# Feed-forward of four transformer blocks: up projection by seven block products, down projection a pair of chunks at a time

## What was changed

The two weight tiles of a pair, each cut into its first and last four input chunks, form a 2 x 2 block matrix (a11 and a12 from the gate tile, a21 and a22 from the up tile). The normed inputs form another: first and last four chunks, first and second half of the tokens. For 20 of the 22 pairs the four blocks of the result come from seven block products, in Winograd's form of Strassen's scheme: VectorE adds up four sums of weight blocks (s1 to s4) for each pair and four sums of input blocks (t1 to t4) once in a stage, and joins the seven products in seven steps on 256 or 384 columns. The first two pairs are plain, in halves of the tokens. Operands are 512 wide now, in six slots of high and low. The down projection no longer waits for 11 chunks: after each pair, half of the down units of the phase (two hidden chunks) before are made, each unit adding two chunks in PSUM and then to `h`; a down tile in the ring holds both chunks of a phase. The ring has five slots of 1024. The side tiles come through a ring of two slots, issued by ScalarE, and TensorE takes them one at a time, two in each pair. Loops over pairs are written out.

```diff
-SLOT = HALF * P
+RING_SLOTS = 5
+RING_FLOATS = 5632
...
-    return [late] + [part for w in ("ada1", "ada2", "ada3") for h in range(2) for part in (
-        ("first", 1, [(s % SIDE, io[w], 0, 24 * h + s) for s in range(4)]),
-        ("up", HALF // 2, [(s % SIDE, io[w], 4, 24 * h + 4 + s) for s in range(4)]))]
+    return [late] + [("side", 1, [(s % 2, io[w], 0, s) for s in range(48)]) for w in ("ada1", "ada2", "ada3")]
...
+    def accumulate(self, pe, tile):
+        side = self.k.side
+        group, j = divmod(tile, 4)
+        if tile == 0:
+            pe.wait_ge(self.products.vec_ready, 1)
+        elif j == 0:
+            pe.wait_ge(self.acc_read, group)
+        slot = side.wait(pe, 0, tile)
+        for b in range(2):
+            mm = self.products.product(pe, self.acc, 2 * j + b, side.ring[:, slot, 512 * b:512 * b + 512])
+        side.done(mm, tile)
...
+PLAIN = 2
+PHASES = FC // 2
...
+    def values(self, name, c):
+        h, n = self.half, self.tokens
+        if name in ("t1", "t2", "t3"):
+            j = int(name[1]) - 1
+            return tuple(x[:, j, c, :] for x in self.k.cross)
+        row, cols = {"b11": (c, slice(0, h)), "t4": (c, slice(h, n)), "b21": (c + 4, slice(0, h)), "b22": (c + 4, slice(h, n))}[name]
+        return tuple(x[:, row, cols] for x in self.k.hn)
...
+    def cross(self, dve, c):
+        h, upper, lower = self.half, self.sq[:, 2 * (c % 2), :], self.sq[:, 2 * (c % 2) + 1, :]
+        t1, t2, t3 = (self.k.cross_raw[:, j, c, :] for j in range(3))
+        if c < 2:
+            dve.wait_ge(self.low_pool, c + 2)
+        for row, dst in ((c, upper), (c + 4, lower)):
+            for a, b, s in spans(self.tokens):
+                dve.scalar_tensor_tensor(out=dst[:, a:b], in0=self.k.h[:, row, a:b], scalar=self.gains[:, row, s:s + 1],
+                                         in1=self.root[:, a:b], op0=ALU.mult, op1=ALU.mult)
+        dve.drain()
+        for a, b, s in self.second_half():
+            if s:
+                dve.scalar_tensor_tensor(out=t1[:, a - h:b - h], in0=upper[:, a:b], scalar=self.context_shifts[:, c:c + 1],
+                                         in1=upper[:, a - h:b - h], op0=ALU.add, op1=ALU.subtract)
+            else:
+                dve.tensor_tensor(t1[:, a - h:b - h], upper[:, a:b], upper[:, a - h:b - h], ALU.subtract)
+        for a, b, s in self.second_half():
+            dve.scalar_tensor_tensor(out=t3[:, a - h:b - h], in0=lower[:, a:b], scalar=self.step_shifts[:, c, s:s + 1],
+                                     in1=upper[:, a:b], op0=ALU.add, op1=ALU.subtract)
+        dve.drain()
+        for a, b, s in self.second_half():
+            dve.scalar_tensor_tensor(out=t2[:, a - h:b - h], in0=lower[:, a:b], scalar=self.shifts[:, c + 4, s:s + 1],
+                                     in1=t1[:, a - h:b - h], op0=ALU.add, op1=ALU.subtract)
+        dve.drain()
+        dve.scalar_tensor_tensor(out=self.fourth[:, c, :], in0=lower[:, 0:h], scalar=self.shifts[:, c + 4, 0:1],
+                                 in1=t2, op0=ALU.add, op1=ALU.subtract).then_inc(self.crossed, 1)
+        dve.drain()
+    def high_cross(self, act, c):
+        act.wait_ge(self.crossed, c + 1)
+        act.activation(self.k.cross[0][:, :, c, :], self.k.cross_raw[:, :, c, :], ACT.Copy).then_inc(self.cross_high, 1)
...
+    def add_first_two(self, dve, n):
+        self.wait_raw(dve, "a11", n)
+        self.wait_raw(dve, "a22", n)
+        if n > PLAIN:
+            dve.wait_ge(self.low_ready, OPERAND_AT["s3", n - 1] + 1)
+        dve.tensor_tensor(self.sums[:, 0, :], self.raw("a21", n), self.raw("a22", n), ALU.add).then_inc(self.sums_ready, 1)
+        dve.drain()
+        dve.tensor_tensor(self.sums[:, 1, :], self.sums[:, 0, :], self.raw("a11", n), ALU.subtract).then_inc(self.sums_ready, 1)
+    def add_last_two(self, dve, n):
+        dve.tensor_tensor(self.sums[:, 2, :], self.raw("a11", n), self.raw("a21", n), ALU.subtract).then_inc(self.sums_ready, 1)
+        if n > PLAIN:
+            dve.wait_ge(self.low_ready, OPERAND_AT["s4", n - 1] + 1)
+        dve.drain()
+        dve.tensor_tensor(self.sums[:, 3, :], self.raw("a12", n), self.sums[:, 1, :], ALU.subtract).then_inc(self.sums_ready, 1)
...
+            def product(name, n, values):
+                p = PRODUCT_AT[name, n]
+                if p < 4:
+                    pe.wait_ge(gated if p < 2 else multiplied, PLAIN)
                 else:
-                    norm.tensor(pe)
-                    early_products(k, pe, norm, split, [(0, GATE, tokens), (1, UPR, tokens)])
-                    if next_c:
-                        sm.accumulate(pe, 0, 0)
-                feed.at, side.at = up, side_base + 2 * h + 1
-                with pe.Fori(0, HALF // 2) as i:
-                    for p in range(2):
-                        chunk(i, p, 2 * i + (p + 1))
-                feed.at = down
-                pe.wait_ge(hid_low_ready, HALF * (h + 1) - 1)
-                pe.wait_ge(y_free, 8 * h + 1)
-                slot = split.wait(pe, 0, 0)
-                for c in range(HALF):
-                    if c == HALF - 1:
-                        pe.wait_ge(hid_low_ready, HALF * (h + 1))
-                    for a, b, _ in spans(tokens):
-                        mm = split.products_of(pe, GATE[:, a:b], (split.high[:, slot, c * P:(c + 1) * P], split.low[:, slot, c * P:(c + 1) * P]),
-                                               (hid[0][:, c, a:b], hid[1][:, c, a:b]), c == 0, c == HALF - 1)
-                mm.then_inc(split.products, 1)
-                for n in range(1, DOWN):
-                    pe.wait_ge(y_free, 8 * h + n + 1)
-                    tile_products(k, pe, n // 4, n % 4, region(k, n % 2, tokens), hid, tokens, split, chunks=range(HALF))
-                    if h:
-                        sums.tensor(pe, n - 1)
-                if h:
-                    sums.tensor(pe, DOWN - 1)
-            feed.at, side.at = base, side_base
+                    before, m = PRODUCTS[p - 4]
+                    if before == "a11":
+                        pe.wait_ge(s1_ready, m - PLAIN + 1)
+                    else:
+                        wait_taken(pe, before, m)
+                slot = operands.wait(pe, OPERAND_AT[name, n])
+                dst = bank(name, n)
+                for c in range(4):
+                    cols = slice(c * P, (c + 1) * P)
+                    high, low = operands.high[:, slot, cols], operands.low[:, slot, cols]
+                    vh, vl = norm.values(values, c)
+                    pe.matmul(dst, high, vh, start=c == 0, stop=False)
+                    pe.matmul(dst, high, vl, start=False, stop=False)
+                    mm = pe.matmul(dst, low, vh, start=False, stop=c == 3)
+                mm.then_inc(operands.products, 1)
+            def unit_products(phase, u, chunks):
+                t, a, b = unit_columns(u)
+                dst = unit_bank(phase, u, b - a)
+                for i in chunks:
+                    entry, at = down_operand(phase, t, i)
+                    slot = operands.wait(pe, OPERAND_AT["down", entry])
+                    high, low = operands.high[:, slot, at:at + P], operands.low[:, slot, at:at + P]
+                    values = [hidden(2 * phase + i, x)[:, a:b] for x in range(2)]
+                    pe.matmul(dst, high, values[0], start=i == 0, stop=False)
+                    pe.matmul(dst, high, values[1], start=False, stop=False)
+                    mm = pe.matmul(dst, low, values[0], start=False, stop=i == 1)
+                    if ends_operand(phase, u) and (i == 1 or phase == PHASES - 1):
+                        mm.then_inc(operands.products, 1)
+                    elif i == 1:
+                        mm.then_inc(unit_done, 1)
...
+            norm.tensor(pe)
+            opening()
+            for n in range(1, PLAIN):
+                plain(n)
+            product("a11", PLAIN, "b11")
+            product("a12", PLAIN, "b21")
+            pe.wait_ge(norm.cross_low, 4)
+            for n in range(PLAIN, FC):
+                product("s2", n, "t2")
+                product("s1", n, "t1")
+                product("s3", n, "t3")
+                if next_c:
+                    sm.accumulate(pe, 4 + 2 * n)
+                if n < FC - 1:
+                    product("a11", n + 1, "b11")
+                    product("a12", n + 1, "b21")
+                if n == PLAIN:
+                    pe.wait_ge(norm.fourth_low, 1)
+                product("a22", n, "t4")
+                product("s4", n, "b22")
+                if next_c:
+                    sm.accumulate(pe, 5 + 2 * n)
+                if n == PLAIN:
+                    pe.wait_ge(norm.root_free, 1)
+                down(n // 2 - 1, units_of(n))
+            if next_c:
+                pe.wait_ge(sm.acc_read, sm.GROUPS)
+            down(PHASES - 1, range(PER))
...
+            for n in range(PLAIN, FC):
+                following("s2", n)
+                put_hidden(n - 1)
```

(230 more changed lines are left out.)

436 lines of the change are left out of this document (277 added, 159 removed).

## The program it belongs to

```python
def swiglu(h, w_in, w_out):
    g, u = jnp.split(h @ w_in, 2, axis=-1)
    return (jax.nn.silu(g) * u) @ w_out

def swiglu_2(h, w1, w3, w2):
    return (jax.nn.silu(h @ w1) * (h @ w3)) @ w2
...
h = h + g2 * swiglu(modulate(h, norm2_g[l], sh2, sc2), ffn_w_in[l], ffn_w_out[l])
...
mod = jax.nn.silu(c) @ ada_w[i] + ada_b[i]
h = x * (1.0 + sc_f) + sh_f
x = layer_norm(ALPHA * x + g_f * swiglu_2(h, ffn_w1[i], ffn_w3[i], ffn_w2[i]), ln_g[i, 1], ln_b[i, 1])
```

## Baseline

| | us |
|---|---|
| time, median of 3 runs | 4067.51 (4053.13 to 4079.05) |
| the profiled execution | 4054.95 |
| its span in the profile | 4052.3 |
| TensorE busy | 3794.8 (94%) |
| VectorE busy | 1373.0 (34%) |
| ScalarE busy | 1249.8 (31%) |
| GpSimd busy | 1260.1 (31%) |
| mean granted TensorE clock | 0.951 of full speed |

### Its profile

The page is one execution under the profiler, slowest core; times in us unless marked ns, Lnnn a source line. Parts: engine busy times, 40 slices in busy tenths (PEclk is TensorE's granted clock), DMA queues, the critical chain, the costliest instruction groups (busy, mean ns, idle before and its releaser), DMA issues. The chain is left out here.

```text
span 4052.3 us, 76771 instructions
## 1 busy us (share of the span) xinstructions
PE 3794.8 (94%) x32494; PEld 3138.7 (77%) x32494; DVE 1373.0 (34%) x2758; ACT 1249.8 (31%) x2182; POOL 1260.1 (31%) x658
## 2 busy tenths in 40 slices
PE   6998999999899999989799999989999989989997
PEld 5877788888777677768698888768888868667785
DVE  3345211111444211175557775251111150643111
ACT  3234311121346322232234443231112142643222
POOL 2201222222334343332233432122222223634442
PEclk8999999999999999999879999999999989999998
DMA  4232232332200434332201100133233112012221
GB/s 175 69 107 100 89 124 89 111 107 83 74 5 32 160 136 166 135 108 107 82 21 30 28 22 24 63 120 110 77 114 130 52 52 74 23 48 86 96 85 71
DMA packets 118121, 342.82 MB, mean 85 GB/s; under 512 B 33103, under 2 KB 39759, under 8 KB 117455
## 3 DMA queue, kind: packets, MB, share of 16 engines
q1 hardware_dynamic: 117839, 338.73, 24.1%
HBM read 323.88 MB, written 16.93 MB: 84 GB/s over the span
## 5 line engine op out<-in xcount | busy, mean ns | idle before, releaser
L204 POOL TENSOR_TENSOR feed_low<-ring,feed_high 128x1024 fp32r<-128x1024 f32 (+1 forms) x236 | 620.5, 2629 | 1324.1 <-ACT feed_high L197 1292.1
L221 PE MATMUL ps<-hn_high,feed_high 128*128 128x512 f32 x2016 | 717.7, 356 | 9.3 <-DVE h L1231 5.1
L221 PE MATMUL ps<-hn_low,feed_high 128*128 128x512 f32 x2016 | 714.4, 354 | 0.0
L221 PE MATMUL ps<-hn_high,feed_low 128*128 128x512 f32 x2016 | 713.2, 354 | 0.0
L221 PEld LDWEIGHTS ps<-hn_high,feed_high 128*128 128x128 f32 x2016 | 381.1, 189 | 91.2 <-issue 24.6
L221 PEld LDWEIGHTS ps<-hn_high,feed_low 128*128 128x128 f32 x2016 | 381.0, 189 | 53.4
L221 PEld LDWEIGHTS ps<-hn_low,feed_high 128*128 128x128 f32 x2016 | 381.2, 189 | 51.4
L1400 DVE TENSOR_TENSOR ps<-feed_gate,ps 128x768 f32<-128x768 f32 (+1 forms) x88 | 73.0, 829 | 969.2 <-PE ps L221 949.2
L197 ACT ACTIVATE feed_high<-ring 128x1024 fp32r<-128x1024 f32 (+1 forms) x240 | 272.7, 1138 | 365.8 <-PE ps L221 365.7
L221 PE MATMUL ps<-feed_hid_high,feed_high 128*128 128x512 f32 (+1 forms) x1056 | 379.7, 360 | 0.0
L221 PE MATMUL ps<-feed_hid_high,feed_low 128*128 128x512 f32 (+1 forms) x1056 | 376.7, 357 | 0.0
(11 more groups left out here) (592 smaller groups left out, 7429.3 us busy)
## 6 DMA issues: line engine op xcount, KB each, us to landing
feed_side_ring<-in_ada SPq DMA_DIRECT2D x144, 512.0 KB, 5.7
ring<-in_ffn_g SPq DMA_DIRECT2D x88, 512.0 KB, 3.5
ring<-in_ffn_u SPq DMA_DIRECT2D x88, 512.0 KB, 3.5
ring<-in_ffn_d SPq DMA_DIRECT2D x64, 704.0 KB, 4.1
diff_side_ring<-in_ada SPq DMA_DIRECT2D x32, 512.0 KB, 4.2
ring<-in_od_in SPq DMA_DIRECT2D x24, 512.0 KB, 3.4
ring<-in_ev_in SPq DMA_DIRECT2D x23, 512.0 KB, 4.3
ring<-in_even_in SPq DMA_DIRECT2D x20, 512.0 KB, 3.8
```

The source lines that it names most:

```text
L204: pool.tensor_tensor(self.low[:, j % self.slots, 0:w], feed.ring[:, slot, 0:w], self.high[:, j % self.slots, 0:w].bitcast(F32), ALU.subtra ...
L221: mm = pe.matmul(dst, weights[a], values[b], start=first and n == 0, stop=last and n == 2)
```

## Measured

Slower: a run takes 2.2% more time than it did.

The changed kernel took 4150.61 us (median of four launches) against 4060.32 us for the kernel before: a ratio of 1.0223, 95% interval 1.0198 to 1.0247. One of its four launches took 7297.55 us and is left out of the ratio; the other three took 4143.74, 4145.83 and 4155.39 us. The profiled executions have spans of 4144.0 and 4052.3 us. The matmul columns did go away; the time went up by some 90 us all the same.

The account below looks back on a forecast made before the run. The prediction took TensorE to bound all four feed-forward stages and summed 4067 - 116 (matmul columns) + 60 (single side tiles) + 20 (waits), about 4032 us, range 3980 to 4105.

Parts of the forecast that it names:

- The matmul columns saved are worth 116 us: Four feed-forward stages: seven products of half the columns replace the up tiles' matmuls, saving 84 + 34 less 2 us.
- Lone side tiles, taken as 60 us between bounds of 33 and 90: Modulation's side tiles on TensorE, now single: extra cost over 33 groups in three stages, taken as 60 us.
- The upper bound of the prediction: Side tiles: a single one costs 0.85 us and 0.34 us to get in and out; 90 us over 33 groups.
- the cheaper reading: Side tiles: only the getting in and out counts, 33 us over 33 groups in three stages.
- VectorE's sums, at 11 us in a pair of 16 us or more, should hide: Steady part of the feed-forward: new VectorE sums, 11 us against a pair's period of 16 us or more, add nothing.
- 20 us of waits at the openings and the ends, and no others: Crossed inputs at each stage's opening, first pair with its kept residual, and the end: 20 us of waits added.
- The other side: Side tiles at 90 us, sums waiting 2 us a pair: near 4150 us, milder 4100; slower by over 1% 0.21.

## Review

### Why the prediction was wrong: lone side tiles, and an in-order VectorE in front of three banks

Forecast were 4032 us, with 3980 to 4105 us as the range; the change measured 4150.6 us against 4060.3 us, 2.2% slower (1.98% to 2.47%). The outcome has two causes that together outweigh the 110 us of matmul columns that the seven products save. Side tiles (weights of the next block's modulation vector) taken one at a time instead of four together cost about 80 us, nearly the whole difference. And VectorE's sums for the seven products cost at least as much as the products save: left out of the changed kernel without side tiles, they were worth 139 us, and in the fourth feed-forward stage, which has no side tiles in either kernel, the time rose from 374.8 to 396.4 us.

- **The matmul columns saved are worth 116 us: right.** At the median distance from start to start, the columns of the four feed-forward stages fell from 1818 to 1707 us, 111 us. A matmul of 384 columns started every 0.17 us, and its price could be read off those of 512 and 256. That TensorE would stay the bound throughout did not hold: in 100 us of the last feed-forward it was busy for 97.56 us instead of 100.00.

- **Lone side tiles, taken as 60 us between bounds of 33 and 90: the mechanism was right, the size too low.** A lone tile of four short records stops the stream of full matmuls for 1.19 us, two together for hardly more, and four for 2.05 us. With the tiles in twos the changed kernel took 4071.8 us against 4054.4 us before, so 79 us of the loss go with one edit in the order of the tiles. Put alone into the old kernel, lone tiles cost it 84 us (4138.4 us). On TensorE, with the waits at these places, the term measured 109 us. The upper bound of the prediction, rounds of 0.43 us with one record of each column group and 0.34 us to get in and out, was the true one: two rounds and 0.34 us are 1.20 us, and 1.19 us were measured. Going down to 60 us, towards the cheaper reading, had no row behind it. By the Trainium skill, TensorEngine Tiling (Array Packing), Key Properties, a change of the tiling mode drains TensorE, and different tiles can load weights and multiply in parallel. The traces are in line with both: a cost of 0.34 us beyond the rounds at each break, and eight records in 1.07 us against four in 1.05 us.

- **VectorE's sums, at 11 us in a pair of 16 us or more, should hide: this step failed.** The size was right: VectorE was busy for 10.7 us of a pair of 16.5 us in the last feed-forward. The overlap was not. Taken out of the changed kernel without side tiles, the four weight sums of each pair were worth 111 us (4034.7 to 3923.4 us) and the input sums at each stage's opening 28 us more (3895.4 us). The average over a pair hid two things. VectorE takes its operations in the order of its program, and the last two weight sums stand between the last join of products and the first addition to `h`; the units of the down projection have three banks of PSUM, which TensorE fills in 3.1 us (18 matmuls at 0.174 us). In one pair of the changed kernel without side tiles the first unit was done near 703 us, but the addition that frees its bank started at 705.04 us, and the product with the gate stood before the second. TensorE waited 64.7 us in 112 such places; without the weight sums it waited 3.4 us in 4. And the last of the sums took 1.62 us where the one ahead of it took 0.69 us. It started at 703.34 us while GpSimd was writing a low part from 702.75 to 704.40 us, and ended 0.56 us after GpSimd was through; the 0.93 us more than the other sum are about the 1.06 us for which the two overlapped. It was so all through the changed kernel: 75 of its 80 last sums started inside a low part of GpSimd's, and each of them ended 0.54 to 0.55 us after GpSimd was through, having taken 1.28 to 2.96 us; the other five took 0.69 us. By the Trainium skill, SBUF — State Buffer, Who interferes with whom, a VectorE instruction with two SBUF inputs and a GpSimd instruction that reads SBUF exclude each other, and the one issued first goes first: the trace agrees in these numbers. How the 111 us divide between the place of the sums in the order and their longer duration was not measured.

- **20 us of waits at the openings and the ends, and no others: too low.** Outside the side tiles TensorE's excess over the pace of its columns grew from 55 to 144 us. Some 22 us of this growth had no term at all: behind the waits at the openings the granted clock fell, to 0.66 in one stretch of 10 us, and 228 full matmuls went at about twice their usual distance, at the lower of the two clock levels (1.2 GHz in place of 2.4), against 26 before.

- **The two causes are not independent, which the sum did not allow for.** Without any side tile the changed kernel still took 4034.7 us, 55 us more than the old one without them (3979.3 us), and TensorE's wait for additions to `h` rose from 19.1 to 64.7 us. The lone side tile right before the down units had covered part of VectorE's lateness. That is why removing all side tiles gave only 116 us (4150.6 to 4034.7 us, against 165 to 185 us by the count of places), and putting them in twos, which leaves the tiles in that place, already 79 us.

- **The other side.** The prediction named a way to 4150 us, lone tiles at their full cost and sums that wait on each other for 2 us a pair, and put a chance of 0.21 on slower. The first part happened. The second named VectorE, but not the mechanism: the waits were those of TensorE for the additions to `h` behind the sums, and all excess outside the side tiles grew by 89 us, 1.1 us a pair. That the figure is the measured one is luck: its terms, 4067 - 116 + 90 + 160, with the 20 us of waits counted within the 160, give 4201 us and not 4150. The upper end of the range, 4105 us, did not hold both terms at their full size, though the 90 us for the side tiles came from rows.

What was not tried: another order on VectorE, with the additions to `h` ahead of the last two weight sums. In that pair ScalarE worked on the gate only from 704.40 us on, after four copies of operands from 702.04 us on, so its order would probably have to change too.

### What to carry to other kernels

A scheme that saves a seventh of the matmuls by sums on another engine is priced by the queue in front of the banks, not by that engine's share of the time: list, for each bank, what stands before the operation that frees it, and give operations their duration under the load of the other engines. Small products in column groups should fill all groups each time that the full stream is broken; count the breaks and not only the records. When a term has two readings, 33 and 90 us, and no row decides between them, take both through to the range.

### What the runs showed of the hardware that was not expected

- Four records of 512 columns in two column groups took 1.05 us, eight in four groups 1.07 us, sixteen 1.92 us. A lone tile is in two groups of the four, so it leaves half of them unused.
- In the changed kernel the last weight sum of a pair (two SBUF operands of 512) had a median of 1.62 us and a least of 0.69 us (80 of them), while each of the other three had a median of 0.69 us. The slow ones are those that started inside a low part of GpSimd's, and they ended 0.55 us after it. GpSimd's low part of a sum had a median of 1.66 us, against 1.29 us for one from the ring. The two excluded each other; neither was merely slowed a little.
- Short waits at a stage's opening cost more than their own length: with them 228 matmuls instead of 26 ran at about twice their usual distance, 22 us in all.
- Taking work away moved waits: with the side tiles gone, a wait on VectorE that had been 19.1 us became 64.7 us, at a granted clock of 1.00 between 650 and 900 us in both.
